# Hybrid trunk step: twenty context sums moved from attention's output stage to the convolution, sixteen dots moved into the recurrent part, modulation pieces spread wider

### What is the reference?

```python
def trunk_layer(x, mod, l, p, ctx):
    sh_a, sc_a, g_a, sh_f, sc_f, g_f = jnp.split(mod.astype(x.dtype), 6, axis=-1)
    h = x * (1.0 + sc_a) + sh_a
    mix, new_ctx = token_mixer(h, l, p, ctx)   # attention, gated conv, recurrent scan
    x = layer_norm(DEEPNORM_ALPHA * x + g_a * mix, p['ln_g'][0], p['ln_b'][0])
    h = x * (1.0 + sc_f) + sh_f
    ff = peer(h, p['peer_wq'], p['peer_keys'], p['peer_u'], p['peer_v'])
    ...

def peer(h, wq, keys, u_tab, v_tab):
    ...   # 8 heads x 16 choices = 128 experts for each token
        ue = jnp.take(u_tab, idx, axis=0)
        ve = jnp.take(v_tab, idx, axis=0)
        act = jax.nn.gelu(jnp.einsum('td,thkd->thk', xb, ue).astype(jnp.float32), approximate=False)
        return jnp.einsum('thk,thkd->td', (g * act).astype(ve.dtype), ve)

def reference(...):
    for l in range(DEPTH):
        m_ctx = (jax.nn.silu(c_ctx) @ mod_w[l] + mod_b[l])[None, None, :]
        y_p, (k_l, v_l, s_l) = trunk_layer(y_p, m_ctx, l, p, None)
        m_lat = (jax.nn.silu(c) @ mod_w[l] + mod_b[l])[:, None, :]
        y_s, _ = trunk_layer(y_s, m_lat, l, p, (cache_attn_k[:, l], cache_attn_v[:, l], state_hgrn[:, l]))
```

### What was edited?

The third group of dots shrinks from 56 to 40 and uses two slots in place of three; the second group, dealt to the recurrent output part, grows from 56 to 72. The convolution's sums grow from 38 to 58 on three slots in place of two, and the output stage of attention keeps 20 of 40. The q/k/v part (38 sums) and the core (12) keep theirs. The twelve modulation chunks of layer 0 stood at units 1, 3, 5, ..., 23 of the core's 32 units; they now stand at 1, 3, 5, 8, 10, 12, 15, 17, 19, 22, 24, 26. The work as a whole is the same.

```diff
@@ attention_core
-        MOD_UNITS = (1, BLOCKS - 1)
+        piece_units = [1 + i * (UNITS - BLOCKS) // PIECES for i in range(PIECES)]
...
         def piece_at(n):
 
-            h, u = where(n)
-            i = len(MOD_UNITS) * h + MOD_UNITS.index(u) if u in MOD_UNITS else PIECES
-            return i if i < PIECES else None
+            return piece_units.index(n) if n in piece_units else None
@@
-DOTS = 16, 56, 56
-BEFORE = DOTS[0], DOTS[0] + DOTS[1]
-SUMS = {"conv": 38, "qkv": 38, "core": 12, "attm": 40}
-PHASES = (("u", DOTS[0], (1, 2)), ("u", DOTS[1], (0, 1, 2, 3, 4)), ("u", DOTS[2], (2, 3, 4)),
-          ("conv", SUMS["conv"], (0, 1)), ("qkv", SUMS["qkv"], (0, 1, 2, 3, 4)), ("core", SUMS["core"], (0, 1, 2, 3, 4)), ("attm", SUMS["attm"], (0, 1, 2)))
+DOTS = 16, 72, 40
+BEFORE = list(itertools.accumulate(DOTS))
+SUMS = {"conv": 58, "qkv": 38, "core": 12, "attm": 20}
+PHASES = (("u", DOTS[0], (1, 2)), ("u", DOTS[1], (0, 1, 2, 3, 4)), ("u", DOTS[2], (3, 4)),
+          ("conv", SUMS["conv"], (0, 1, 2)), ("qkv", SUMS["qkv"], (0, 1, 2, 3, 4)), ("core", SUMS["core"], (0, 1, 2, 3, 4)), ("attm", SUMS["attm"], (0, 1, 2)))
```

### What does the profiler show before the change?

How to read it: one execution, slowest core, us unless ns; L and a number is a source line. 1 busy time by engine, 2 the same in 40 slices (tenths; PEclk the granted TensorE clock), 3 DMA queues, 4 the chain that set the end, 5 groups by cost and what they waited for, 6 DMA issues and landing times. The chain is left out here.

```text
span 6211.5 us, 91045 instructions
## 1 busy us (share of the span) xinstructions
PE 5281.0 (85%) x33928; PEld 3626.9 (58%) x33928; DVE 4241.6 (68%) x8325; ACT 2379.5 (38%) x5537; POOL 1890.8 (30%) x1833
## 2 busy tenths in 40 slices
PE   7979889998968888888789798899998788888886
PEld 6759778787753333333267597777876533333332
DVE  3147767896787777777741477778987877777677
ACT  1123672223424444444421236722252344444444
POOL 0002424432233333333300023244313233333332
PEclk8989999999989999999999899999999999999999
DMA  8834117877569999999976431178726799999998
GB/s 342 337 145 143 68 47 271 296 256 260 202 234 421 421 421 421 420 418 417 419 289 256 160 131 64 55 278 303 254 99 244 299 421 421 421 421 420 418 417 351
DMA packets 296524, 1813.63 MB, mean 292 GB/s; under 512 B 35120, under 2 KB 58864, under 8 KB 141940
## 3 DMA queue, kind: packets, MB, share of 16 engines
q0 software_dynamic: 221184, 1342.28, 54.2%
q1 hardware_dynamic: 74902, 465.54, 19.6%
HBM read 1792.74 MB, written 17.04 MB: 291 GB/s over the span
## 5 line engine op out<-in xcount | busy, mean ns | idle before, releaser
L2165 PE MATMUL ex_ps_y<-ring,peer_small 128*128 128x512 f32 x1632 | 793.1, 614 | 203.9 <-ACT peer_small L2115 201.4
L2165 PE MATMUL ex_ps_y<-early,peer_small 128*128 128x512 f32 x1632 | 786.5, 610 | 196.8 <-ACT peer_small L2115 194.5
L2006 DVE CUSTOM_DVE_ANT_0 early<-early,ex_ps_h 128x1024 f32<-128x1024 f32 x408 | 497.8, 1220 | 295.2 <-DMA early<-in_peer_uv,ex_index 291.8
L2006 DVE CUSTOM_DVE_ANT_0 ring<-ring,ex_ps_h 128x1024 f32<-128x1024 f32 x408 | 497.7, 1220 | 287.9 <-DMA ring<-in_peer_uv,ex_index 284.9
L2107 ACT ACTIVATE ex_act<-ex_dot 128x1 f32<-128x1 f32 x1024 | 205.4, 201 | 1260.0 <-DVE ex_dot L2006 1258.9
L2165 PEld LDWEIGHTS ex_ps_y<-ring,peer_small 128*128 128x128 f32 x1632 | 286.4, 192 | 627.3 <-issue 627.1
L2165 PEld LDWEIGHTS ex_ps_y<-early,peer_small 128*128 128x128 f32 x1632 | 285.7, 191 | 617.7 <-issue 617.2
L1742 POOL DMA_INDIRECT early<-in_peer_uv,ex_index x408 | 397.2, 973 | 627.1 <-PE ex_ps_y L2165 560.7
L1742 POOL DMA_INDIRECT ring<-in_peer_uv,ex_index x408 | 387.0, 949 | 659.4 <-PE ex_ps_y L2165 603.5
L2427 POOL DMA_INDIRECT ctx_rows<-in_peer_uv,ctx_iu x256 | 314.4, 1228 | 815.0 <-DMA rec_bounds<-lb_rows 250.9
L2434 POOL DMA_INDIRECT ctx_rows<-in_peer_uv,ctx_iv x256 | 301.8, 1179 | 689.7 <-DVE ctx_y L2463 483.9
(11 more groups left out here) (544 smaller groups left out, 12497.1 us busy)
## 6 DMA issues: line engine op xcount, KB each, us to landing
ring<-in_w_in SPq DMA_DIRECT2D x75, 2048.0 KB, 8.9
ci_w<-in_w_in SPq DMA_DIRECT2D x35, 2048.0 KB, 9.6
ring<-in_w_branch SPq DMA_DIRECT2D x23, 2048.0 KB, 9.7
ring<-in_mod_w SPq DMA_DIRECT2D x22, 2048.0 KB, 9.1
room<-in_peer_wq SPq DMA_DIRECT2D x14, 1024.0 KB, 25.7
co_w<-in_w_out SPq DMA_DIRECT2D x4, 2048.0 KB, 13.7
ring<-in_peer_wq SPq DMA_DIRECT2D x4, 2048.0 KB, 13.1
co_w<-in_peer_wq SPq DMA_DIRECT2D x4, 2048.0 KB, 7.6
```

Of the source, the lines that this page charges most:

```text
L2006: V.tensor_tensor_reduce(out=row, in0=row, in1=ps_h[:], scale=1.0, scalar=0.0, op0=ALU.mult, op1=ALU.add, accum_out=dot[n % 2][:, s:s + 1] ...
L2165: last = nc.tensor.matmul(ps_y[n % 2][:, c:c + 512], diag[s % DIAGS], v_row[slot(n, s)][:, c:c + 512], start=s == 0, stop=s == TOPK - 1)
```

### How fast was the old version?

| | |
|---|---|
| time, median of 3 | 6220.03 us (6219.42 to 6228.54) |
| profiled execution: its own time, its span | 6213.37 us, 6211.5 us |
| PE (TensorE matmul) busy | 5281.0 us, 85% |
| DVE (VectorE) busy | 4241.6 us, 68% |
| ACT (ScalarE) busy | 2379.5 us, 38% |
| POOL (GpSimd) busy | 1890.8 us, 30% |
| granted TensorE clock, mean | 0.964 of full speed |
| DMA | 1813.63 MB, mean 292 GB/s |

### What was expected?

TensorE was taken to bound most of the mixer, with VectorE pacing it in places. Output stage -18, recurrent part +12, convolution +3 and core -5 summed to -8 us, so 6212 us, range 6190 to 6234 us.

### Did it help?

Run time stayed within half a per cent, up by 0.22%.

The changed kernel took 6234.55 us (median of 13, 6231.89 to 6244.75) against 6223.16 us (median of 13, 6212.61 to 6231.06) of the kernel before: a ratio of 1.0022, 95% interval 1.0014 to 1.0030, so some 9 to 19 us slower.

A forecast was written before the change was run, and what follows sets the result against it.

The forecast's parts named there:

- The convolution, forecast at +1.5 us a layer: Convolution: 6.1 us more VectorE work a layer on an already full stretch, costing +1.5 us a layer, +3 in all.
- The recurrent part, forecast at +6 us a layer: Recurrent part: sixteen more dots add 19.5 us of VectorE work, costing +6 us a layer, +12 in all.
- nearly closes: Recurrent part, 970 to 1060 us: VectorE has 67.64 us of work in 90; the new dots nearly use up its slack.
- Two thirds of the new dots: Recurrent part: some two thirds of the sixteen added dots were expected to land between 970 and 1060 us.
- The expected relief of the convolution by its sixteen fewer dots: Convolution: 16 x 1.22 us of dots leave against 20 x 1.28 us of added sums, net 6.1 us more.
- The output stage, forecast at -9 us a layer: Attention's output stage: twenty fewer sums free 25.6 us of VectorE a layer, giving about 9 us back, -18 in all.
- The 12.1 us wait for the last low part: Ahead of the output projection: TensorE's largest single idle piece there, of which 3 to 4 us would come back.
- The pieces, forecast at -5 us in layer 0 alone: Attention core, layer 0: three of eleven gaps get a third unit and their weight-load waits go, -5 us.
- The way to a slower kernel: Recurrent part: slots cannot cycle faster, all 19.5 us come through, output gain halves; +28, 6248 us; slower had chance 0.16.
- The sum -18 + 12 + 3 - 5 = -8 us: Whole kernel: output stage -18, recurrent part +12, convolution +3 over two layers, core of layer 0 -5; so 6212 us.

### Why the forecast of a small gain was wrong

**The main cause.** The forecast was 8 us faster, 6212 us; the kernel took 6234.55 us, some 11 us more than before. It is slower because the recurrent part and the convolution of each layer pay more for the moved dots and sums than attention's output stage gives back: in the profiled executions +35.5 and +39.2 us (layer 0, layer 1) against -28.5 and -23.5 us, with -6.9 us from the modulation pieces in layer 0. The larger part of that price, by the estimate below, is not the vector work itself. It is VectorE waiting, in program order, for a gathered row that has not landed, with the emptying of a PSUM tile or the split of the next weights behind it.

Two runs of the changed kernel show this. With the gathers cut to 512 bytes a row (landing in 2.8 to 3.5 us in place of 5.9 to 6.3) and VectorE's work left whole, the recurrent part and the convolution came down by 29.4 and 30.1 us, to within 6.1 and 9.1 us of the kernel before, and the kernel to 6173 us. With about 32 us of VectorE's work a layer taken out and the gathers whole, the two parts came down by only 8.3 and 13.7 us. Not all of the 29.4 us is price of the change: with short gathers VectorE waited 22.8 us for rows in layer 0, where the kernel before had waited 32.3 and the changed one 54.5. An estimate in proportion puts 22.2 of 31.7 us, and so about 21 of the 29.4 us, down to the waits that the change added; layer 1 gives 21 of 30.1 by the same working (waits of 29.3, 57.2 and 17.8 us). So the longer waits account for about 21, and for 30 at most, of the 35 to 39 us a layer. The rest is left to the added work and to how it is bunched; the runs do not separate these.

The short gathers also took load off the DMA queues, but load is not what made the waits: in a run with one slot less for the sums and one more for the dots the queues were less busy in the convolution (0.71 against 0.79), a gather landed no later, and the kernel still took 6298.7 us, 62 more than the changed one by the ratios.

**The convolution, forecast at +1.5 us a layer, cost 22.3 and 23.6.** This is the step that failed most. Its 6.1 us of added vector work was right in kind (VectorE's busy time in layer 0 grew by 9.7 us), but 1.5 us of lost time stood for it without a working of its own, on a row that showed VectorE busy for 39.35 of 40 us, and the waits for rows had no term. These rose in this part from 14.9 to 27.9 us, TensorE's waits for its weights' low halves from 9.4 to 21.1. Nor is work alone what this part answers to: with 18.8 us of VectorE's work taken out of it, it became only 3.8 us shorter.

The slots were not counted either. One turn of a slot takes about 1 us of issue, 6 of landing and 1.2 to 1.3 of vector work, some 8.3 us. In a convolution of 230.4 us the kernel before gave each turn 12.3 us for a dot (56 on three slots) and 12.1 for a sum (38 on two); the change gives 11.5 (40 on two) and 11.9 (58 on three). That is tighter, but still above the turn, so a count of slots alone would not have given the 22 us; dots and sums come in bunches between tiles, and how much that does is open. Where the count falls to the turn or below it does tell: 56 dots on two slots would have had 8.2 us each, and the part with the sums alone moved took 288.1 us; 58 sums on two slots 7.9 us, and it took 280.6 us.

**The recurrent part, forecast at +6 us a layer, cost 13.2 and 15.6.** Sixteen more dots raised VectorE's busy time by 17.9 us and its waits for gathers from 17.4 to 26.6 us in layer 0. That the slack "nearly closes" was read from busy time alone; the 17.4 us of waits for gathers, which were in the trace of before, had no term. Two thirds of the new dots were counted for the stretch from 970 to 1060 us; in the matching stretch of the changed kernel (974 to 1081 us) 49 dots stand where 35 stood, fourteen of the sixteen. With the dots alone moved the part took 175.0 us against 161.6, the same as in the full change, so this term belongs to the dots.

**The expected relief of the convolution by its sixteen fewer dots hardly came by itself.** With only the dots moved, the convolution gave back 4.2 and 2.2 us for 15.5 us less of vector work (layer 0), and the kernel was 25 us slower than before. The dots' move pays in another way: with only the sums moved the kernel was 61 us slower, and with pieces, dots and sums together some 14 us by the ratio. The parts alone add up to 80 (61, 25 and -6). The difference of 66 us lies in the convolutions: by the two parts alone they should have cost 53.5 and 59.6 us more, and they cost 22.3 and 23.6, since the sums leave the dots two slots and 40 dots wait less on them than 56 (VectorE's waits for rows there were 27.9 us against 53.8 with the sums alone, its busy time 204.3 against 220.0).

**The output stage, forecast at -9 us a layer, gave 28.5 and 23.5.** The direction was right and the size was off by a factor of 2.6 to 3.2. The 12.1 us wait for the last low part, of which 3 to 4 us were to go, fell by 9.3 to 2.8. VectorE's busy time fell by 26.6 us in layer 0, and its waits for the rows of the sums, which had no term, fell from 25.1 us with forty sums to 4.5 with twenty. TensorE's waits for VectorE fell from 29.2 to 7.3 us and its busy time by 6.5 us.

**The clock, which had no term, added to each miss.** Each stretch's change is the sum of two things that the rows show: TensorE's waits for VectorE and its own busy time for the same matmuls. Recurrent part and convolution of layer 0: waits 18.2 to 39.1 us (+20.9), busy 370.5 to 385.1 us (+14.6), together the 35.5 us. Output stage: -21.9 and -6.5 us, together the 28.5 us to 0.1. The mean granted clock went from 0.96 and 1.00 to 0.92 and 0.95 where the waits grew and from 0.91 to 0.95 where they shrank. What lies behind the means is more or fewer stretches at the lower of the two levels (1.2 in place of 2.4 GHz) after TensorE had stood still: in the changed kernel it stood idle for 2.96 us up to 1203.25 us, and the granted clock was 0.50 from there to 1209.4 us and 1.00 before and behind. The Trainium skill, TensorE: Matmul & The Clock Gate, "What's actually happening", says that the throttled state is the default and activity releases it; the trace agrees, with 0.99 in the convolution once TensorE's waits there were back at 9.6 us, with the short gathers.

**The pieces, forecast at -5 us in layer 0 alone, gave -6.9 and nothing in layer 1**; moved by themselves they made the core 5.8 us shorter and the kernel 6 us faster (0.9989, interval 0.9980 to 0.9998). That step and its mechanism, a third attention unit in three of eleven gaps to cover the 2 MB load, held: TensorE's waits for the loads fell from 18.1 us in eleven to 11.5 in eight.

**The way to a slower kernel was named but priced on the wrong parts.** It had the slots as the limit in the recurrent part (+19.5 us a layer; 13.2 and 15.6 came) and kept the convolution at +1.5. VectorE's waits for rows grew by 9.2 us in the recurrent part and by 13.0 in the convolution, on which the forecast put nothing. The sum -18 + 12 + 3 - 5 = -8 us should have read -52.0 + 28.8 + 45.9 - 7.0 = +15.7 us, by the two profiled executions. That the total still came within 0.4% of what was measured is luck: 34 us too little gain in the output stages stood against 60 us too little loss in the other two parts.

What stays open: how much of the waits is the length of a landing and how much the bunching of dots and sums between tiles. No run had a sixth slot or dealt the dots and sums otherwise between the tiles.

### What carries over to other kernels?

Work that is hung into an in-order engine between the steps another engine needs has two prices, its own time and the wait for its data; count for each slot the turn (issue, landing, use) and set it against how often the slot is asked for, before moving a count from one stage to another. Here that count points at the two worst deals (61 us above the kernel before, 62 above the changed one), not at the loss of the change itself. Look for waits on data in the rows of before also where the engine seems to have slack. And when one part of a change looks bad alone (+61 us here), its partner may be what makes it bearable, so time parts alone and together.

### What did the runs show of the hardware?

A gather of 128 rows took 5.9 to 6.3 us in the median from issue to landing with 4096 bytes a row and 2.8 to 3.5 us with 512 bytes (recurrent part and convolution of layer 0 in the changed kernel and in the one with short gathers); the shortest were 4.3 and 2.4 us. An eighth of the bytes so bought only about half of the time. The Trainium skill, DMA: Bandwidth & Descriptors, "Anatomy of one DMA — SWDGE (gpsimd) path", puts a fixed cost of about 2.0 us on each such transfer beside its bytes; the shortest short gather, 2.4 us, agrees.

In the convolution of layer 0 of the changed kernel, from 1195.6 us on, VectorE started nothing behind a dot that waited 2.33 us for its row: an emptying and a weight split that waited for nothing stood behind it, and TensorE idled 2.96 us for that split. The Trainium skill, PSUM — Partial Sum Buffer, "Engine vs sequencer instructions", says that this engine's queue is strict first in, first out; the trace agrees.
